# Output weights at the ninth group, constants within the projection, casts moved between stages, and a fourth x buffer in routing

## What was changed

- The constants of routing (iotas, the triangular mask, their conversions) no longer stand at the start of the program but behind the issue of the casts at the end of the x tiles. `gall` is cleared on VectorE instead of GpSimd.
- The first two x tiles are requested ahead of the first block of `w_in`.
- Among the x tiles stand 6 casts (tiles 6, 9, ... 21) instead of 12; behind the last x tile 28 instead of 29.
- `w_out` is requested at group 9 instead of 13, waiting only for the readers of the values up to there, and 17 casts follow it instead of 6.
- Routing has four x buffers instead of three, requests x two tiles ahead instead of one, and is left with 9 casts instead of 13.

```diff
-        (eight GpSimd operations and six VectorE operations for the constants)
...
-        S.op("pool", lambda e: e.memset(gall, 0.0), writes=[b_gall])
+        S.op("dve", lambda e: e.memset(gall, 0.0), writes=[b_gall])
...
             elif t == 4:
                 load_wblk(2)
-            elif t % 2:
+            elif t % 3 == 0 and t > 5:
                 cast_next(1)
...
+        x_load(0)
+        x_load(1)
         load_wblk(0)
-        for t in range(NXS):
-            x_load(t)
+        x_load(2)
+        x_load(3)
         load_wblk(1)
...
-        cast_next(len(pieces) - 19)
+        cast_next(len(pieces) - 26)
+        (the same constants, writing b_junk4 too)
         tables()
...
         for gi, gr in enumerate(groups):
+            if gi == 9:
+                b_wout.w, b_wout.r = b_VA.w, dict(b_VA.r)
+                S.dma("pool", lambda e: e.dma_start(out=wout_b, in_=w_out.rearrange("(k p) c -> p k c", p=128)),
+                      writes=[b_wout])
+                cast_next(17)
             if gi == 13:
-                S.dma("pool", lambda e: e.dma_start(out=wout_b, in_=w_out.rearrange("(k p) c -> p k c", p=128)),
-                      writes=[b_wout, b_VA])
                 S.dma("sp", lambda e: e.dma_start(out=gffn, in_=g_ffn.partition_broadcast(128)), writes=[b_gffn, b_VA])
-                cast_next(6)
...
-        xs3 = [A.alloc((1024,), F32) for _ in range(3)]
+        xs3 = [A.alloc((1024,), F32) for _ in range(4)]
...
         def a3_s0(t):
-            s = t % 3
-            for t_ in ((0, 1) if t == 0 else (t + 1,)):
+            for t_ in ((0, 1, 2) if t == 0 else (t + 2,)):
                 if t_ < 16:
-                    S.dma("pool", lambda e, t_=t_: e.dma_start(out=xs3[t_ % 3], in_=xl[128 * t_:128 * (t_ + 1), :]),
-                          writes=[b_xs3[t_ % 3]])
+                    S.dma("pool", lambda e, t_=t_: e.dma_start(out=xs3[t_ % 4], in_=xl[128 * t_:128 * (t_ + 1), :]),
+                          writes=[b_xs3[t_ % 4]])
             if first:
                 load_expert(0, (first.pop(0),))
-            else:
+            elif t != 8:
                 cast_next(1)
```

More of the change, by code:

```diff
@@ L288, in build_nc @@
         bnd_dst = nc.gpsimd.to_reg(2 * NTOK - 1)
[L289 to L309, removed]
         S.op("pool", lambda e: e.memset(ident_f, 0.0), writes=[b_ident])
@@ L526, in build_nc @@
         assert xc[0] >= 26
-        cast_next(len(pieces) - 19)
+        cast_next(len(pieces) - 26)
+        S.op("pool", lambda e: e.iota(prio_i[:, 0:4], pattern=[[-1, 4]], base=4, channel_multiplier=0), writes=[b_rc, b_junk4])
+        S.op("pool", lambda e: e.iota(prio_i[:, 4:12], pattern=[[-1, 8]], base=8, channel_multiplier=0),
+             reads=[b_rc], writes=[b_rc, b_junk4])
+        S.op("pool", lambda e: e.iota(idp1_i, pattern=[[256, 16], [1, 2]], base=1, channel_multiplier=2),
+             reads=[b_rc], writes=[b_rc, b_junk4])
+        S.op("pool", lambda e: e.iota(yrow, pattern=[[256, 16], [1, 2]], base=0, channel_multiplier=2),
+             reads=[b_rc], writes=[b_rc, b_junk4])
+        S.op("pool", lambda e: e.iota(ramp_i, pattern=[[1, CAP]], base=0, channel_multiplier=0),
+             reads=[b_rc], writes=[b_rc, b_junk4])
+        S.op("pool", lambda e: e.iota(thr_i, pattern=[[CAP, NRD]], base=CAP, channel_multiplier=0),
+             reads=[b_rc], writes=[b_rc, b_junk4])
+        S.op("pool", lambda e: e.memset(every, 1.0), writes=[b_rc])
+        S.op("pool", lambda e: e.affine_select(out=before, in_=every, pattern=[[1, 128]],
+                                               compare_op=ALU.is_gt, fill=0.0, base=0, channel_multiplier=-1),
+             reads=[b_rc], writes=[b_rc, b_junk4])
+        S.op("dve", lambda e: e.tensor_copy(out=prio, in_=prio_i), reads=[b_rc, b_junk4], writes=[b_rc])
+        S.op("dve", lambda e: e.tensor_copy(out=idp1, in_=idp1_i), reads=[b_rc, b_junk4], writes=[b_rc])
+        S.op("dve", lambda e: e.tensor_copy(out=ramp, in_=ramp_i), reads=[b_rc, b_junk4], writes=[b_rc])
+        S.op("dve", lambda e: e.tensor_copy(out=thr, in_=thr_i), reads=[b_rc, b_junk4], writes=[b_rc])
+        S.op("dve", lambda e: e.memset(mrun, 0.0), writes=[b_mrun])
+        S.op("dve", lambda e: e.memset(epst, EPS), writes=[b_eps])
         tables()
@@ L852, in build_nc @@
         assert A.top <= r3_off
-        b_xs3 = [Buf("xs3_%d" % i) for i in range(3)]
+        b_xs3 = [Buf("xs3_%d" % i) for i in range(4)]
         b_mixn = [Buf("mixn%d" % i) for i in range(2)]
@@ L936, in a3_s2 @@
         def a3_s2(t):
-            s = t % 3
+            s = t % 4
             for hf in range(2):
```

## The program it belongs to

```
h    = rmsnorm(x, g_mix)
proj = h @ w_in                                  # 1024 -> 2304: q, k, v of both head groups
oa   = dilated_attention(qa, ka, va, slopes)     # 8 heads, (128,1), (512,4), (2048,16)
ob   = windowed_gqa_sink(qb, kb, vb, sink)       # 8 query heads, 2 kv heads, +-128 window
mix  = concat([rmsnorm(oa, g_grp_a), rmsnorm(ob, g_grp_b)])
x    = x + mix @ w_out
h    = rmsnorm(x, g_ffn)
x    = x + hier_moe(h, ...)                      # top-1 group of 4, top-2 of 8 SwiGLU experts in it
gate = sigmoid(rmsnorm(x, g_ple) @ w_ple_gate)
x    = x + (p @ w_ple_proj) * gate
y    = rmsnorm(x, g_final)
```

## The kernel as it stood

| | |
|---|---|
| time, median of 3 runs | 1546.56 us (1540.61 to 1557.55) |
| profiled execution | 1540.6 us, span of its slowest core 1539.3 us |
| spans of the cores | 1512.5 to 1539.3 us |
| granted TensorE clock, mean of a core | 0.820 to 0.836 |
| busy: TensorE, VectorE, ScalarE, GpSimd | 71%, 38%, 30%, 18% |
| chain that ended last | DMA 39%, TensorE 37%, VectorE 11%, issue 8% |
| of it, DMA `arena<-xl` | 13% of the span |
| `wbf<-wexp`, 60 issues of 1024 KB | 64.3 us median from issue to landing |
| `arena<-xl`, 40 issues of 512 KB | 20.1 us median from issue to landing |

### Profiler output for the unedited kernel

How to read it: one execution, slowest core, us unless ns; L and a number is a source line. 1 busy time by engine, 2 the same in 40 slices (tenths; PEclk the granted TensorE clock), 3 DMA queues, 4 the chain that set the end, 5 groups by cost and what they waited for, 6 DMA issues and landing times.

```text
span 1539.3 us, 22477 instructions; the slowest of 8 cores (1512.5 to 1539.3 us)
## 1 busy us (share of the span) xinstructions
PE 1094.4 (71%) x7835; PEld 689.0 (45%) x7835; DVE 589.0 (38%) x1138; ACT 455.3 (30%) x735; POOL 282.2 (18%) x321
## 2 busy tenths in 40 slices
PE   0568898999999988486765367687566566772983
PEld 0224343556556444254445355466444454651431
DVE  0424443445455344365543322122121111223797
ACT  0323311424334354442222012122111111223762
POOL 1201410000001000010000324233222222315600
PEclk9989999968678698697885588788788878885997
DMA  8799999999999990489994798999999999998952
GB/s 141 103 155 163 161 109 108 108 107 109 109 106 109 134 108 1 96 142 156 152 156 78 215 264 219 264 217 248 244 240 250 238 238 237 222 225 186 212 157 110
DMA packets 77253, 253.93 MB, mean 165 GB/s; under 512 B 16806, under 2 KB 22982, under 8 KB 69200
## 3 DMA queue, kind: packets, MB, share of 16 engines
q0 software_dynamic: 58864, 172.53, 72.5%
q1 hardware_dynamic: 15968, 75.71, 15.0%
q10 hardware_dynamic: 2304, 4.20, 0.8%
HBM read 338.35 MB, written 101.20 MB: 286 GB/s over the span
## 4 chain that ended last, share of the span: by engine, by line
DMA 39%; PE 37%; DVE 11%; issue 8%; ACT 3%; POOL 1%; DVEq 1%; SPq 0%; ACTq 0%; POOLq 0%
DMA arena<-h2d,arena 22%; DMA arena<-xl 13%; PE ps L610 7%; PE ps L467 5%; PE ps L592 5%; PE ps L580 4%; PE ps L1213 4%; PE ps L1194 4%; PE ps L650 2%; DMA arena<-y,arena 1%; DMA arena<-w_rg 1%; PE ps L931 1%; PE ps L1443 1%; DVE arena L1481 1%; PE ps L975 1%
## 5 line engine op out<-in xcount | busy, mean ns | idle before, releaser
L596 ACT ACTIVATE arena<-ps 128x1024 bf16<-128x1024 f32 (+4 forms) x152 | 137.3, 916 | 194.5 <-PE ps L592 192.1
L467 PE MATMUL ps<-arena 128*128 128x512 bf16 (+1 forms) x760 | 178.0, 395 | 23.4 <-DVE arena L426 17.7
L1194 PE MATMUL ps<-arena 128*128 128x192 bf16 x2048 | 176.0, 247 | 1.1 <-ACT arena L1180 1.1
L1194 PEld LDWEIGHTS ps<-arena 128*128 128x128 bf16 x2048 | 171.4, 98 | 8.1 <-issue 1.3
L1213 PE MATMUL ps<-arena 128*96 128x512 bf16 x512 | 140.3, 425 | 15.1 <-DVE arena L1201 8.3
L1173 PE MATMUL ps<-arena 96*128 96x96 bf16 x512 | 36.5, 232 | 159.9 <-DMA arena<-h2d,arena 159.2
L467 PEld LDWEIGHTS ps<-arena 128*128 128x128 bf16 x760 | 75.6, 102 | 116.8 <-issue 43.3
L1226 POOL DMA_INDIRECT y<-arena x64 | 60.9, 951 | 336.4 <-ACT arena L1218 277.1
L610 PE MATMUL ps<-arena 128*65 128x128 bf16 (+5 forms) x784 | 113.1, 267 | 0.8 <-ACT arena L596 0.8
L1173 PEld LDWEIGHTS ps<-arena 96*128 96x128 bf16 x512 | 30.9, 112 | 164.7 <-issue 164.6
L1213 PEld LDWEIGHTS ps<-arena 128*96 128x96 bf16 x512 | 65.4, 138 | 78.8 <-issue 55.0
(11 more groups left out here) (168 smaller groups left out, 1425.6 us busy)
## 6 DMA issues: line engine op xcount, KB each, us to landing
wbf<-wexp POOLq DMA_DIRECT2D x60, 1024.0 KB, 64.3
arena<-wbf SPq DMA_DIRECT2D x60, 1024.0 KB, 18.7
arena<-wexp POOLq DMA_DIRECT2D x36, 1024.0 KB, 31.6
arena<-xl POOLq DMA_DIRECT2D x40, 512.0 KB, 20.1
y<-arena SPq DMA_DIRECT2D x16, 512.0 KB, 2.9
arena<-w_in POOLq DMA_DIRECT2D x3, 1536.0 KB, 30.7
h2d<-arena ACTq DMA_DIRECT2D x16, 256.0 KB, 12.1
arena<-w_out POOLq DMA_DIRECT2D x1, 2048.0 KB, 28.7
```

The lines of the kernel that those rows point to most:

```text
L467: S.op("pe", lambda e, k=k, pb=pb, t0=t0, n=n: e.matmul(psb(pb)[:, 0:n], lhsT=lhs_fn(k), rhs=hT[:, k, t0:t0 + n], start=(k == 0), stop=(k ...
L596: S.op("act", lambda e: e.activation(out=PT[pi][0:nk, :, 0:w], in_=ps[0:nk, sb:sb + 2, 0:w], func=AF.Exp, scale=0.125), reads=[b_ps[sb], b ...
L1194: self.T.op("pe", lambda e, k=k, f=f, bk=bk, wt=wt, c0=c0: e.matmul(psb(bk)[:, c0:c0 + CAP], lhsT=wt[sl][:, k, 128 * f:128 * (f + 1)], rhs ...
```

## On the chip

New time over old: 0.972, so faster.

The changed kernel takes 1504.28 us (median of 4 runs, 1500.41 to 1506.15). Beside these runs the kernel before took 1545.88 us (median of 4, 1540.61 to 1557.55). The ratio is 0.972, with a 95% interval of 0.966 to 0.978: 41.6 us less. The two profiled executions, of 1540.6 and 1504.8 us, are 35.8 us apart, because the one before was the fastest of its four.

What follows compares the result with a forecast made beforehand. Where the change acts, DMA queues were taken to bound the kernel more than engines. 62 us of idle used, against 20 us more casts and some 15 us of gaps, gave about 25: 1546.6 - 25 = 1522 us, range 1499 to 1543.

Steps and rivals of the forecast that it cites:

- The rival: Projection start: the new order of first transfers is the gain; under 12 us less, ratio above 0.992; no chance given.
- The projection ends 25 to 30 us sooner.: Projection: six casts, 58 us of queue, leave the x tiles' time; TensorE can't follow by that much, so 25 to 30 us.
- This discount: Projection: 25 to 30 us sooner, beside about 27 us idle, perhaps 10 us low clock and about 3.5 us earlier start.
- Perhaps 10 us of low clock.: Projection, TensorE before 200 us: perhaps 10 us of low clock come on top of about 27 us idle time.
- Casts under attention cost nothing.: Attention: it is bound by TensorE, so the casts under it cost nothing.
- A backlog of zero to two casts at the start of routing.: Start of routing: with attention 28 us earlier, the queue arrives about full, zero to two casts behind.
- The price forecast for a cast: GpSimd's queue: at 108 GB/s, one cast of 1024 KB costs an estimated 9.7 us.
- The last x tile of routing lands 25 us earlier.: Routing: x tiles set the pace; with 60 casts instead of 58 up to the last one, it lands about 25 us earlier.
- 15 us of new gaps early in the projection: Early projection: the queue gets some 15 us of new gaps, set against 62 us of idle time used up.
- The fourth buffer saves waiting but adds no throughput.: Routing: the fourth x buffer saves waiting but adds no throughput; no size given.

## Afterwards

### Why the forecast was right, and too small

**What was forecast and what came.** Forecast was 1522 us, 25 us less than before, in a range of 1499 to 1543. Measured were 1504.3 us, 41.6 us less (ratio 0.972, interval 0.966 to 0.978). The direction and the range held; the gain was underrated by 17 us.

**The cause, as far as the traces carry it.** Fewer casts (background conversions of expert weights, 1024 KB each) stand in front of the projection's x tiles in the one DMA queue that carries both, so the last x tile lands 35.4 us sooner, and the projection ends 36.1 us sooner (mean of eight cores, 277.9 to 241.8 us). The mean span falls by 37.5 us (1528.5 to 1491.0); all other stages together give 1.4 us.

In both traces, on every core, the transfers of GpSimd's queue up to routing's last x tile landed in the order in which they were issued. So the time up to the landing of an x tile can be told apart: each transfer is charged with the time from the landing before it, or from its own issue if that was later, to its own landing, and what is left is time with nothing issued and not yet landed (mean of eight cores, us; on most cores one to three landings of expert weights early in routing are missing from a trace, and their time is in the transfer behind them or counted as nothing outstanding):

| up to the landing of | | casts in front | time of the casts | other transfers | nothing outstanding | landed at |
|---|---|---|---|---|---|---|
| the projection's last x tile | before | 9 | 81.6 | 95.7 | 14.6 | 191.9 |
| | after | 5 | 46.0 | 98.0 | 12.5 | 156.6 |
| routing's last x tile | before | 58 | 562.8 | 168.5 | 74.2 | 805.4 |
| | after | 60 | 583.7 | 168.0 | 12.5 | 764.2 |

In the projection the casts account for the whole difference: their time falls by 35.6 us and the landing comes 35.4 us sooner, while the other two columns change by 2 us each, in opposite ways. The last x tile landed between 188.9 and 193.0 us on the cores before, and between 153.1 and 160.2 us after. The end of the projection follows that landing by the same time in both kernels, 86.0 and 85.2 us. The casts in front of an x tile fell by four, from 9 to 5, and not by six: of the 12 and the 6 that the program issues in the steps of the x tiles, three and one come behind the request of the last x tile, as x is requested four tiles ahead. They show in the issues as 32 and 29 casts in a row, where 29 and 28 were issued behind the x tiles (slowest core of each kernel, 0 before and 3 after):

```profile
175.73 0.53 POOL L412 DMA_DIRECT2D arena<-xl  x1 [4.92 <-DVE arena L428]
176.25 22.14 POOL L395 DMA_DIRECT2D wbf<-wexp  x32
```

```profile
148.70 20.00 POOL L373 DMA_DIRECT2D wbf<-wexp  x29
```

On TensorE of core 0 the same gain shows like this. Its idle time while x tiles arrive falls from 27.3 to 3.0 us (24.3 us). Its busy time there falls from 112.7 to 100.0 us for nearly the same work, as the granted clock rises from 0.89 to 1.00 (12.7 us). The stretch starts about 3 us sooner, and the rest of the projection gives back 1 us: 39 us on this core. That x tiles had been what TensorE lacked is shown from the other side by ScalarE, which waited 62.1 us for them and now waits 6.5 us; the median time of an x tile in the projection from issue to landing fell from 19.8 to 8.5 us on core 0.

The rival is the new order of the first transfers, with two x tiles ahead of the first weights. No kernel with one of the two parts alone was run, so no run parts them, but the landings leave the order little. At 57 us the changed kernel is one x tile ahead, 7 landed instead of 6 on core 0, and that core's x tiles took about 2 us each; up to the last x tile its queue had nothing outstanding for 2.1 us less (mean of the cores). From 57 us on the queue before never rested until the last x tile had landed, so with nine casts still in it an earlier start alone could move that landing by about those 2 us. How much the order changed for the blocks of weights and for TensorE's own path, the two traces can't tell apart.

**Step by step.**

- *"The projection ends 25 to 30 us sooner."* It was 36. The forecast named three terms with nearly the right sizes: 27 us of idle time, 10 us of low clock, 3.5 us from the start, which add up to 40. It then took only 25 to 30 of them, without a row that said why. This discount failed, though it isn't a term of the sum that gave 1522 us, which is judged below. Measured were 24, 13 and 3 on core 0. The reason it gave, that six casts or 58 us leave the queue and TensorE can't follow by that much, miscounted the casts: four left, 35.6 us, and TensorE followed by all of it.
- *"Perhaps 10 us of low clock."* Right, and 12.7 us. The clock before fell just where TensorE had been short of tiles. These are stretches of 10 us of core 0 in the kernel before:

```profile
80.00:90.00 10.00, 4.82 (x29) 2.14 (x26) 2.77 (x6) 1.94 (x4) 1.25 (x2) 0.88 0.99 154
90.00:100.00 10.00, 7.00 (x28) 3.00 (x29) 2.90 (x5) 0.59 (x1) 0.56 (x1) 0.61 1.07 173
100.00:110.00 10.00, 8.88 (x48) 4.14 (x47) 2.75 (x5) 2.37 (x5) 1.23 (x2) 1.00 0.99 153
```

  From 80 to 90 us it worked for 4.82 of 10 us, and in the next stretch the mean clock was 0.61, so most of that stretch ran at the lower of the two levels, 1.2 GHz. In the third, where it worked for 8.88 us, the clock was whole again (1.00). By the Trainium skill, "TensorE: Matmul & The Clock Gate", section "What's actually happening", the throttled clock is the default and activity releases it; the trace agrees, with 0.61 behind the gap and 1.00 in the 103 us of the changed kernel in which TensorE hardly paused. That it doesn't tell the whole of the clock is shown by attention, in the last section.
- *"Casts under attention cost nothing."* It holds: attention took 354.1 us before and 354.5 us after, though the DMA engines had 58 us of rest at its end before and none after.
- *"A backlog of zero to two casts at the start of routing."* It was larger. When the first x tile of routing was requested, the last cast from attention had yet to land for 24.5 us (mean; 18.0 to 33.0 on the cores), and two to four casts landed in that time. On core 3 the request is at 599.28 us, casts land until 627.1 us, and the tile lands at 628.4, 29.13 us after its request; before, on core 0, it took 5.1 us. The queue moved meanwhile, by stretches of core 3 in the changed kernel:

```profile
605.00:615.00 10.00, 1.01 (x8) 0.78 (x8) 0.83 (x3) 6.49 (x20) 0.00 (x0) 0.50 1.02 111
615.00:625.00 10.00, 6.55 (x24) 2.58 (x24) 1.71 (x3) 0.00 (x0) 0.00 (x0) 0.68 1.01 134
625.00:635.00 10.00, 3.87 (x10) 1.38 (x11) 3.43 (x6) 1.65 (x4) 1.27 (x2) 0.66 1.03 232
```

  111 GB/s is near the rate where casts ran almost alone before (108), and 232 GB/s belongs to x tiles and expert weights, which came after the casts. The price forecast for a cast, 9.7 us, holds: the casts in the table took 9.1 to 9.7 us each in the mean. The Trainium skill, "DMA: Bandwidth & Descriptors", section "Two DMAs through the same engine are not ordered", says that in one queue of one DMA engine descriptors start in order; that the transfers of this queue landed in the order of issue, and the x tile behind casts issued over 170 us before it, agrees with it.
- *"The last x tile of routing lands 25 us earlier."* It lands 41.2 us earlier (mean, 805.4 to 764.2 us), and the first gather of tokens follows it by 55.6 us before and 56.3 us after. The forecast's sum was 62 us of idle queue used up, less 20 us for two more casts, less 15 us of new gaps early in the projection. By the last two rows of the table above, the time with nothing outstanding fell by 61.7 us, and casts took 20.9 us more (58.8 and 19.0 us on core 4, where no landing is missing). No new gaps came: in the projection that time was 14.6 us before and 12.5 us after. So this step failed in one term, the 15 us of gaps, where none were measured; without it the forecast's own sum gives 42 us. The 25 us forecast for the whole kernel are this sum, so it is this term that made the forecast too small. That the landing, the first gather and the span fall by 41.2, 40.5 and 37.5 us (means) shows that the path was the right one.
- *"The fourth buffer saves waiting but adds no throughput."* Consistent with the traces. The median time from issue to landing of routing's 16 x tiles rose from 31.3 to 35.5 us on core 0, and VectorE's waits for them went from 47.8 to 31.4 us there, while routing lasted 231.8 and 228.4 us. It wasn't undone alone.

**Why routing with four casts fewer was not faster.** Routing issues 9 casts instead of 13 and shortened by 4.8 us in the mean, less than cores differ among themselves. Two of the four had stood behind the last x tile and delayed nothing. The other two were made up for by the backlog: between the first request of x and the last landing, 11 casts landed before and 12.1 after (mean of the cores), in 109.7 and 113.2 us. The backlog follows from a sum: the queue rested for 54.8 us at the end of attention (mean); a projection that ends 36 us sooner takes 36 of them away, and four more casts before routing need 39 us, together 20 us more than there was, where 24.5 us were measured. What the later part (the 17 casts, `w_out` at group 9, four x buffers) is worth was not run. An estimate: with the shorter projection alone the queue would have kept some rest before routing, and routing's last x tile would have landed 173.4 us after the first request, as before, and not 167.9 us as it did, so about 5 us later.

### What to carry to other kernels

When one queue carries both tiles that an engine waits for and work that nobody waits for yet, sum the queue's work and its rest up to the last urgent tile, by the order of the requests and not by the place in the program, and move the patient work to a stage that an engine bounds. The gain is the idle time between the tiles and also the low clock behind the pauses, here 24 us and 13 us on core 0. When the terms have been read from rows, add them as they stand: a discount, or a loss such as the 15 us of gaps, needs a row of its own.

### What the runs showed that was not expected

How evenly TensorE ran once the tiles came in time: a clock of 1.00 over 103 us on core 0, busy for 97% of it. In attention, where it is busy for 328 of 354 us (93%), its mean clock is 0.80 in the changed kernel and was 0.79 from 280 to 575 us in the one before. So full supply in the projection gave the full clock, and high busy time in attention did not. What separates the two isn't told by these traces.
